# ScalarE in the causal heads: the copy of the last block's transposed weights is put ahead of the swaps of the next head's query rows

## The chip, the cores and the metric

One Trainium2 chip, one of its cores. The metric is device microseconds of one execution of the whole program, taken as the median of several runs. The program is written engine by engine, with semaphores between them; nothing reorders the instructions of an engine's list.

## The reference

The program computes two layers of one block type and one layer of another on a sequence of 512 tokens with 2048 features, in float32. Each layer of the first type has an input projection, a state-space branch, a convolution branch, a differential attention branch, and an output projection. The change lies in the attention branch, which runs once in each of the two layers (DEPTH is 2) and has four heads:

```
q = apply_rope(rmsnorm(q.reshape(b, S, H, 2, D), q_norm_w), cos, sin)
k = apply_rope(rmsnorm(k.reshape(b, S, H, 2, D), k_norm_w), cos, sin)
s = einsum("bqhcd,bkhcd->bhcqk", q_blk, k) * scale        # blocks of 128 queries, causal
p = softmax(where(mask, s, -inf)); w = p[:, :, 0] - lam * p[:, :, 1]
o = einsum("bhqk,bkhe->bqhe", w, v)
o = rmsnorm(o, subln_w) * (1.0 - lambda_init); o * silu(z)
```

The rotary step apply_rope needs, beside each row of q and k, the row 32 places away: x1·c − x2·s and x2·c + x1·s. Those partner rows are what the "swaps" bring.

## The kernel before, in words

The projections are the bulk of the work. Each weight tile of 2048 x 128 is a "unit": SyncE loads it (L2621), GpSimd splits it into a high and a low part in four pieces (L2584 and L2586), and TensorE multiplies it with the 512 tokens in 48 matmuls of 128 x 512 (L433), three per slice of 128 rows. The order of all work on each engine is written out by hand. To keep TensorE busy, the units of the next head are cut into quarters of 12 matmuls, and these are laid between the small steps of attention.

In layer l, heads h = 0, 1, 2 are written as one loop on each engine, and head 3 is written out by itself after it. Each head has four blocks of 128 queries, qb = 0 to 3. For a block, TensorE makes the scores (L655), VectorE masks them and finds the maxima (L2164), ScalarE takes the exponentials (L1313), VectorE makes the weights of the block (L2170 to L2176), TensorE transposes them (L665) into bank 3 or bank 7, ScalarE copies the transposed weights to wT (`turn`, L1320, 128 x 512 for the last block), and TensorE multiplies them with the values (`values`, L676). After the last block, ScalarE squares and copies the head's output (`output`, L1328 and L1330), TensorE adds the squares over the partitions (`finish`, L682), VectorE reads that sum (`mean`, L1782) and scales the head (L2188).

Meanwhile each head prepares q and k of the next one. VectorE normalises q and then k of head h + 1 (L1787 to L1791, then L2132, which signals "unit"). ScalarE waits for each of them and issues four DMAs that swap the rows, 64 KB each (`swap`, L1290: swap(l, h + 1, 0) is q's, swap(l, h + 1, 1) is k's). VectorE makes the cosine part (L2142), then the mean above, then the sine part from the swapped rows and the sum (`rope`, L2148 and L2150), q first.

TensorE's order at the end of a head is: transposes of block 3, the ninth quarter (12 matmuls), values of block 3, the tenth quarter, finish, two quarters more, the transposes of the next head's values (L640), and the scores of the next head. The `values` wait for the copy wT of the block; `finish` waits for the square of `output`.

ScalarE's order at the end of a head is: roots (the reciprocal roots of q and k, L1283), the swap of q, the evacuation of the value unit u1 from its bank to raw[2] (`evac`, L1025), the copy of block 3 (`turn(h, 3)`), the swap of k, `output(h)`. Whatever stands behind a waiting instruction in this list waits too. The issue of a swap's four DMAs takes ScalarE's queue itself; the engine does no other work in that time.

Of the kernel before, what the change touches and what calls it, by code (L numbers as in the profile page):

```python
# [110 lines left out]
def att_after(l, h):  # L111

    if h == 3:
        return [("az", l, 1), ("az", l, 2), ("az", l, 3)]
    return [("k", l, h + 1), ("v", l, h + 1), ("q", l, h + 2) if h < 2 else ("az", l, 0)]
# [90 lines left out]
def chunks(ap):  # L206
    return ap.rearrange("p (c n) -> p c n", n=P)
# [804 lines left out]
def scalar_engine(nc, io, m, s):  # L1012
# [3 lines left out]
    def fence(*name):  # L1016
        act.mark("fence", *name)
        a.wait_ge(*pe.at("fence", *name))
        a.wait_ge(*dve.at("fence", *name))

    def evac(name, dst):
        u = UNIT[name]
        a.wait_ge(*s.unit.at(u))
        a.wait_ge(*act.now())
        a.activation(dst, bank[BANK[u]][:, :], ACT.Copy).then_inc(*act.inc("evac", u))  # L1025

    def rstd(dst, tmp, *name):
        a.wait_ge(*dve.at("ms", *name))
        a.wait_ge(*act.now())
        a.activation(dst, tmp, ACT.Abs_reciprocal_sqrt).then_inc(*act.inc("rs", *name))  # L1030
# [12 lines left out]
    def fetch_x(stage):  # L1043
        for n in range(4):
            at = slice(4 * n, 4 * n + 4)
            a.wait_ge(*dve.at("h_lo", ("out", stage), 4 * n + 3))
            a.dma_start(m.xT[:, at, :], io["xs"][at, :, :].rearrange("a p n -> p a n")).then_inc(*s.xr[n].inc(stage))

    def round_y(stage, lo, hi):
        a.wait_ge(*act.now())  # L1050
        a.activation(flat(m.h_hi[:, lo:hi, :]), flat(m.y[:, lo:hi, :]), ACT.Copy).then_inc(*act.inc("h_hi", stage, lo))
# [218 lines left out]
    def square(l, h, n):  # L1270
        q = m.att
        if h:
            a.wait_ge(*dve.at("qk", l, h - 1, 1))
        a.wait_ge(*act.at("evac", UNIT["qk"[n], l, h]))
        a.wait_ge(*act.now())
        a.activation(q.tq[n][:, :], m.raw[n], ACT.Square).then_inc(*act.inc("sq", l, h, n))

    def roots(l, h):
        q = m.att
        for n in range(2):  # L1280
            a.wait_ge(*dve.at("ms", "qk", l, h, n))
            a.wait_ge(*act.now())
            a.activation(q.tq[n][:, :], q.uq[n][:, :], ACT.Abs_reciprocal_sqrt).then_inc(*act.inc("rs", "qk", l, h, n))  # L1283

    def swap(l, h, n):
        q = m.att
        a.wait_ge(*dve.at("unit", l, h, n))
        for at in (0, 64):
            for dst, src in ((at, at + 32), (at + 32, at)):
                a.dma_start(q.tq[n][dst:dst + 32, :], q.uq[n][src:src + 32, :]).then_inc(*s.half[n].inc("att", l, h))  # L1290

    def attention(l):
        q = m.att
        fence("att", l)

        def values_in(h):
            a.wait_ge(*pe.at("vt", l, h))
            a.wait_ge(*act.now())
            a.activation(q.vtok[:, :, :], chunks(bank[2 if h else 6][:, :]), ACT.Copy).then_inc(*act.inc("vtok", l, h))

        def gate(h):
            if h >= 2:
                a.wait_ge(*dve.at("gated", l, h - 2))
            a.wait_ge(*act.now())
            a.activation(q.tq[h % 2][:, :], m.raw[(3, 0, 1, 2)[h]], ACT.Tanh, scale=0.5).then_inc(*act.inc("silu", "az", l, h))

        def scores(h, qb):
            n, w, b = 4 * h + qb, (qb + 1) * P, qb % 2
            sm = q.sm[b]
            a.wait_ge(*dve.at("max", l, n))  # L1310
            for c in range(2):
                a.wait_ge(*act.now())
                a.activation(q.sc[b][c][:, 0:w], q.sc[b][c][:, 0:w], ACT.Exp, scale=0.125, bias=sm[:, 2 + c:3 + c],  # L1313
                             accum_out=sm[:, 4 + c:5 + c]).then_inc(*act.inc("exp", l, n))

        def turn(h, qb):
            n, b = 4 * h + qb, qb % 2
            a.wait_ge(*pe.at("turn", l, n))
            a.wait_ge(*act.now())
            a.activation(q.wT[b][:, 0:qb + 1, :], chunks((bank[3], bank[7])[b][:, 0:(qb + 1) * P]),  # L1320
                         ACT.Copy).then_inc(*act.inc("wT", l, n))

        def output(h):
            a.wait_ge(*pe.at("values", l, 4 * h + 3))
            if h:
                a.wait_ge(*dve.at("o", l, h - 1))
            a.wait_ge(*act.now())
            a.activation(q.t0[:, :], bank[6][:, :], ACT.Square).then_inc(*act.inc("osq", l, h))  # L1328
            a.wait_ge(*act.now())
            a.activation(m.y[:, 12 + h, :], bank[6][:, :], ACT.Copy).then_inc(*act.inc("oT", l, h))  # L1330

        values_in(0)
        for h in range(3):
            u0, u1, u2 = att_after(l, h)
            scores(h, 0)
            scores(h, 1)
            turn(h, 0)
            square(l, h + 1, 0)
            turn(h, 1)
            scores(h, 2)  # L1340
            evac(u0, m.raw[1])
            square(l, h + 1, 1)
            scores(h, 3)
            turn(h, 2)
            roots(l, h + 1)
            swap(l, h + 1, 0)
            evac(u1, m.raw[2])
            turn(h, 3)
            swap(l, h + 1, 1)
            output(h)  # L1350
            rstd(q.t0[:, :], q.t1[:, :], "att", l, h)
            a.wait_ge(*dve.at("unit", l, h + 1, 0))
            evac(u2, m.raw[0] if h < 2 else m.raw[3])
            values_in(h + 1)
        u0, u1, u2 = att_after(l, 3)
        scores(3, 0)
        a.wait_ge(*dve.at("qk", l, 3, 1))
        gate(0)
        turn(3, 0)
        scores(3, 1)  # L1360
        turn(3, 1)
        evac(u0, m.raw[0])
        scores(3, 2)
        gate(1)
        turn(3, 2)
        scores(3, 3)
        evac(u1, m.raw[1])
        turn(3, 3)
        stage = ("out", l)
        a.wait_ge(*pe.at("read", l, 0))  # L1370
        round_y(stage, 0, 4)
        gate(2)
        output(3)
        a.wait_ge(*pe.at("read", l, 1))
        round_y(stage, 4, 8)
        a.wait_ge(*pe.at("read", l, 2))
        round_y(stage, 8, 12)
        evac(u2, m.raw[2])
        gate(3)
        for h in range(3):  # L1380
            a.wait_ge(*dve.at("gated", l, h))
            round_y(stage, 12 + h, 13 + h)
        rstd(q.t0[:, :], q.t1[:, :], "att", l, 3)
        a.wait_ge(*dve.at("gated", l, 3))
        round_y(stage, 15, 16)
        fetch_x(l)
# [374 lines left out]
    for l in range(DEPTH):  # L1761
        ssd(l)
        conformer(l)
        attention(l)
        out_product(l)
# [1001 lines left out]
```

## Time and profile before

| | us |
|---|---|
| median of 3 runs | 3124.18 (3119.71 to 3124.83) |
| the profiled execution | 3115.12 |
| its span, first to last instruction | 3113.5 |

The profile is of one execution, on the one core. Its times count from the first instruction. Busy time is given per engine: PE is TensorE's matmuls, PEld its weight loads, DVE VectorE, ACT ScalarE, POOL GpSimd, and ACTq the queue in which ScalarE issues DMAs. "Idle before" is time in which an engine had nothing running, with the instruction whose end released it. The column PEclk gives the clock granted to TensorE as a share of 2.4 GHz: 1.00 is that level, and 0.50 is 1.2 GHz. The changed statement is executed six times: heads 0, 1 and 2 in each of two layers. They lie at 480 to 620 us and at 1295 to 1435 us of the span.

### The profile page before, as it was taken

How to read it: one execution, taken by the hardware profiler on the slowest of the kernel's cores; microseconds unless marked ns; L12 is line 12 of the kernel's file. 1: busy time of each engine (PE TensorE's matmuls, PEld its weight loads, DVE VectorE, ACT ScalarE, POOL GpSimd, SP SyncE). 2: the span in 40 equal slices, each digit the busy share in tenths (PEclk: the TensorE clock that was granted, in tenths of full speed). 3: DMA queues.
4: the chain of work that ended last, by engine and by line, in shares of the span. 5: the costliest groups of instructions: out<-in, count | busy, mean ns of one | idle time of the engine just before them, and what ended most of it. 6: DMA issues, size and time to landing. Idle time of an engine off the chain costs nothing.

```text
span 3113.5 us, 39486 instructions
## 1 busy us (share of the span) xinstructions
PE 2999.8 (96%) x15184; PEld 2355.1 (76%) x15184; DVE 1760.7 (57%) x2350; ACT 1000.8 (32%) x1712; POOL 1986.1 (64%) x1860
## 2 busy tenths in 40 slices
PE   8999999999999999999999999999999999899997
PEld 5887777788778878777877777777777777687686
DVE  7645887751474569777217433335787778800512
ACT  6344123320134331334013232324444444411422
POOL 6666676576676656756767555556577776666374
PEclk9999999999999999999999999999999999999998
DMA  5322222233223322222422222222122212242222
GB/s 209 109 102 102 83 100 75 81 141 135 106 85 109 108 83 100 87 78 75 176 104 97 98 71 83 72 83 73 68 70 80 82 69 82 77 146 95 68 86 90
DMA packets 59339, 298.66 MB, mean 96 GB/s; under 512 B 6512, under 2 KB 7408, under 8 KB 29200
## 3 DMA queue, kind: packets, MB, share of 16 engines
q1 hardware_dynamic: 36960, 251.67, 23.0%
q10 hardware_dynamic: 22192, 44.48, 4.2%
q8 instruction: 120, 1.97, 0.3%
q14 instruction: 67, 0.55, 0.1%
HBM read 274.04 MB, written 16.84 MB: 93 GB/s over the span
## 4 chain that ended last, share of the span: by engine, by line
PE 76%; DVE 11%; ACT 5%; POOL 4%; issue 2%; DMA 1%; ACTq 1%; DVEq 0%; POOLq 0%
PE bank L433 66%; POOL w_lo L2586 3%; POOL w_hi L2584 1%; DVE rec_ex L2423 1%; PE bank L777 1%; DMA w_raw<-in_wall 1%; ACT att_sc L1313 1%; PE bank L786 1%; PE bank L794 1%; PE bank L870 1%; DVE rec_lk L2436 1%; DVE att_sc L2164 1%; ACT rec_ex L1576 1%; PE bank L957 1%; PE bank L845 1%
## 5 line engine op out<-in xcount | busy, mean ns | idle before, releaser
L433 PE MATMUL bank<-h_hi,w_lo 128*128 128x512 f32 x3712 | 1503.6, 405 | 25.3 <-POOL w_lo L2586 15.8
L433 PE MATMUL bank<-h_hi,w_hi 128*128 128x512 f32 x3712 | 1456.2, 392 | 0.0
L433 PE MATMUL bank<-h_lo,w_hi 128*128 128x512 f32 x3712 | 1453.7, 392 | 0.0
L2586 POOL TENSOR_TENSOR w_lo<-w_raw,w_hi 128x512 fp32r<-128x512 f32 x928 | 1304.3, 1405 | 77.4
L2584 POOL TENSOR_SCALAR w_hi<-w_raw 128x512 fp32r<-128x512 f32 x928 | 705.0, 760 | 1014.9 <-PE bank L433 926.9
L433 PEld LDWEIGHTS bank<-h_hi,w_lo 128*128 128x128 f32 x3712 | 702.4, 189 | 232.6 <-issue 49.4
L433 PEld LDWEIGHTS bank<-h_hi,w_hi 128*128 128x128 f32 x3712 | 701.1, 189 | 151.2
L433 PEld LDWEIGHTS bank<-h_lo,w_hi 128*128 128x128 f32 x3712 | 702.7, 189 | 147.1 <-issue 10.6
L1025 ACT ACTIVATE raw<-bank 128x512 f32<-128x512 f32 x148 | 88.6, 598 | 393.1 <-PE bank L433 354.1
L2089 DVE SCALAR_TENSOR_TENSOR bank<-cfm_up,par,bank 128x512 f32<-128x512 f32 x232 | 175.4, 756 | 8.3
L1796 DVE TENSOR_TENSOR sumsq<-sumsq,bank 128x512 f32<-128x512 f32 x80 | 55.0, 688 | 179.4 <-ACT bank L1709 145.2
L2250 DVE TENSOR_TENSOR xT<-bank,xT 128x512 f32<-128x512 f32 x32 | 22.1, 692 | 218.6 <-PE bank L433 218.1
L2423 DVE TENSOR_TENSOR rec_ex<-rec_cum 128x512 f32<-128x512 f32 x112 | 131.1, 1170 | 3.8
L1403 ACT ACTIVATE bank<-xT 128x512 f32<-128x512 f32 x32 | 19.3, 602 | 267.7 <-DVE xT L2250 267.7
L1576 ACT ACTIVATE rec_ex<-rec_ex 128x512 f32<-128x512 f32 x112 | 72.5, 647 | 73.2 <-DVE rec_ex L2423 68.9
L1483 ACT ACTIVATE band_sc<-band_sc,band_sm 128x512 f32<-128x512 f32 x64 | 46.3, 723 | 131.4 <-DVE band_sm L2376 130.4
L2434 DVE TENSOR_TENSOR rec_lq<-rec_ex,rec_qs 128x512 f32<-128x512 f32 x56 | 53.8, 961 | 54.2 <-ACT rec_ex L1576 45.1
L2373 DVE CUSTOM_DVE_ANT_0 band_sc<-bank,band_con 128x512 f32<-128x512 f32 x64 | 44.3, 692 | 62.9 <-PE bank L777 56.6
L1994 DVE TENSOR_TENSOR ssd_xdd<-bank,ssd_cur 128x512 f32<-128x512 f32 x16 | 11.1, 692 | 109.4 <-PE bank L535 109.4
L1836 DVE SCALAR_TENSOR_TENSOR h_lo<-xT,par,h_hi 128x512 fp32r<-128x512 f32 x48 | 53.8, 1122 | 30.1 <-ACT h_hi L1055 27.6
L1313 ACT ACTIVATE att_sc<-att_sc,att_sm 128x128 f32<-128x128 f32 (+3 forms) x64 | 36.1, 563 | 69.8 <-DVE att_sm L2167 68.2
L2401 DVE TENSOR_TENSOR xT<-bank,band_gz 128x512 f32<-128x512 f32 x8 | 5.5, 692 | 91.9 <-PE bank L794 91.8
(368 smaller groups left out, 2731.2 us busy)
## 6 DMA issues: line engine op xcount, KB each, us to landing
w_raw<-in_wall SPq DMA_DIRECT2D x230, 1024.0 KB, 4.9
x_scratch<-xT ACTq DMA_DIRECT2D x12, 1024.0 KB, 5.2
xT<-x_scratch ACTq DMA_DIRECT2D x12, 1024.0 KB, 8.9
ssd_abc<-acs_scratch ACTq DMA_DIRECT2D x16, 512.0 KB, 3.7
first_xin<-in_x SPq DMA_DIRECT2D x4, 1024.0 KB, 10.6
out<-last_z SPq DMA_DIRECT2D x4, 1024.0 KB, 4.1
w_raw<-in_wall SPq DMA_DIRECT2D x8, 256.0 KB, 9.8
att_tq<-att_uq ACTq DMA_DIRECT2D x32, 64.0 KB
```

Of the source, the lines that this page charges most:

```text
L433: mm = t.matmul(bank[BANK[u]][:, :], w[:, CS16[k]], h[:, k, :], start=(k == 0 and w is m.w_lo[b]), stop=(k == KT - 1 and w is m.w_hi[b] an ...
L1025: a.activation(dst, bank[BANK[u]][:, :], ACT.Copy).then_inc(*act.inc("evac", u))
L1313: a.activation(q.sc[b][c][:, 0:w], q.sc[b][c][:, 0:w], ACT.Exp, scale=0.125, bias=sm[:, 2 + c:3 + c], accum_out=sm[:, 4 + c:5 + c]).then_i ...
L1483: a.activation(sc[hh][:, :], sc[hh][:, :], ACT.Exp, scale=0.125, bias=sm[:, 2 + hh:3 + hh], accum_out=sm[:, 4 + hh:5 + hh]).then_inc(*act. ...
L1576: a.activation(at, at, ACT.Exp, scale=scale).then_inc(*act.inc("decay", j, n))
L1796: v.tensor_tensor(m.sumsq[:, :], m.sumsq[:, :], sq, ALU.add).then_inc(*dve.inc(*name))
L1836: v.scalar_tensor_tensor(m.h_lo[:, j, :], m.xT[:, j, :], gain(m, stage)[:, j:j + 1], m.h_hi[:, j, :].bitcast(F32), ALU.mult, ALU.subtract) ...
L2089: v.scalar_tensor_tensor(dst, q.up[:, k:k + T], w[:, k:k + 1], acc[:, :], ALU.mult, ALU.add).then_inc(*dve.inc("uc", l, c))
L2423: v.tensor_tensor(halves(ex[:, :, :], d, h, 1 - 2 * d), of, edge, ALU.subtract).then_inc(*dve.inc("diff", j, n))
L2434: v.tensor_tensor(q.lq[b][:, :], ex[:, 1, :], q.qs[:, :], ALU.mult).then_inc(*dve.inc())
L2584: g.tensor_scalar(m.w_hi[b][:, part], m.w_raw[b][:, part], 1.0, 1.0, ALU.mult, ALU.mult).then_inc(*s.hi.inc(u, n))
L2586: g.tensor_tensor(m.w_lo[b][:, part], m.w_raw[b][:, part], m.w_hi[b][:, part].bitcast(F32), ALU.subtract).then_inc(*s.lo.inc(u, n))
```

## The change

One statement moves within the loop over heads 0 to 2 on ScalarE. The copy of block 3 is made before the swap of q is issued and before the value unit is evacuated; the swap of k and `output` stay behind it. Head 3, the other engines, and all waits are as they were.

```
             scores(h, 3)
             turn(h, 2)
             roots(l, h + 1)
+            turn(h, 3)
             swap(l, h + 1, 0)
             evac(u1, m.raw[2])
-            turn(h, 3)
             swap(l, h + 1, 1)
             output(h)
             rstd(q.t0[:, :], q.t1[:, :], "att", l, h)
```

## Rows read from the trace of the kernel before

**Rows 1.** The page: busy time and share of the span of each engine, instructions.
```profile
PE 2999.8 (96%) x15184; PEld 2355.1 (76%) x15184; DVE 1760.7 (57%) x2350; ACT 1000.8 (32%) x1712; POOL 1986.1 (64%) x1860
```
**Rows 2.** The page: shares of the chain by engine; GpSimd's group, busy, mean | idle.
```profile
PE 76%; DVE 11%; ACT 5%; POOL 4%; issue 2%; DMA 1%; ACTq 1%; DVEq 0%; POOLq 0%
...
L2584 POOL TENSOR_SCALAR w_hi<-w_raw 128x512 fp32r<-128x512 f32 x928 | 705.0, 760 | 1014.9 <-PE bank L433 926.9
```
**Rows 3.** Waits of TensorE, whole span: total us, times, longest us.
```profile
PE bank L676 <- ACT att_wT L1320: 9.2, 6, 2.1
```
**Rows 4.** Timeline of TensorE, layer 0, head 1: start, us, ..., [idle before].
```profile
551.18 0.60 PE L665 MATMUL bank<-con,att_sc 128*128 128x128 f32 x4
...
556.59 2.08 PE L676 MATMUL bank<-att_wT,att_vtok 128*128 128x128 f32 x8 [2.06 <-ACT att_wT L1320]
...
561.93 1.02 PE L682 MATMUL bank<-att_t,con 128*128 128x512 f32 x2
```
**Rows 5.** Timeline of ScalarE, the same head.
```profile
552.70 2.45 ACTq L1290 DMA_DIRECT2D att_tq<-att_uq  x4
555.25 0.60 ACT L1025 ACTIVATE raw<-bank 128x512 f32<-128x512 f32 x1 [5.36 <-DVE newton L1787]
555.93 0.60 ACT L1320 ACTIVATE att_wT<-bank 128x512 f32<-128x512 f32 x1
558.10 2.44 ACTq L1290 DMA_DIRECT2D att_tk<-att_uk  x4
560.66 0.60 ACT L1328 ACTIVATE att_t<-bank 128x512 f32<-128x512 f32 x1 [4.13 <-DVE att_rq L2142]
```
**Rows 6.** Timeline of VectorE, the same head.
```profile
557.16 0.90 DVE L2132 SCALAR_TENSOR_TENSOR att_uk<-raw,par,att_tk 128x512 f32<-128x512 f32 x1
...
562.99 0.69 DVE L1782 TENSOR_SCALAR att_t<-bank 128x512 f32<-128x512 f32 x1 [2.23 <-PE bank L682]
...
565.31 0.69 DVE L2148 TENSOR_TENSOR att_tk<-att_tk,con 128x512 f32<-128x512 f32 x1
```
**Rows 7.** Stretches: us, busy (x) of PE, PEld, DVE, ACT, POOL, PEclk, DMA, GB/s.
```profile
554.50:556.50 2.00, 0.02 (x1) 0.00 (x0) 1.97 (x2) 1.16 (x2) 1.92 (x3) 1.00 0.39 98
556.60:559.90 3.30, 3.30 (x12) 3.01 (x13) 3.02 (x4) 0.00 (x0) 3.22 (x3) 0.50 0.09 22
```
**Rows 8.** Timeline of all engines, layer 0, head 0.
```profile
504.83 0.60 PE L665 MATMUL bank<-con,att_sc 128*128 128x128 f32 x4
...
505.02 2.44 ACTq L1290 DMA_DIRECT2D att_tq<-att_uq  x4
...
508.91 1.16 PE L676 MATMUL bank<-att_wT,att_vtok 128*128 128x128 f32 x8 [0.74 <-ACT att_wT L1320]
...
509.55 2.44 ACTq L1290 DMA_DIRECT2D att_tk<-att_uk  x4
...
512.75 1.12 PE L682 MATMUL bank<-att_t,con 128*128 128x512 f32 x2
...
514.70 1.18 DVE L2148 TENSOR_TENSOR att_tq<-att_tq,con 128x512 f32<-128x512 f32 x1
```
**Rows 9.** Timeline of TensorE, layer 1, head 1.
```profile
1369.83 1.16 PE L676 MATMUL bank<-att_wT,att_vtok 128*128 128x128 f32 x8 [1.60 <-ACT att_wT L1320]
1374.57 1.13 PE L682 MATMUL bank<-att_t,con 128*128 128x512 f32 x2 [0.81 <-ACT att_t L1328]
```
**Rows 10.** Stretches elsewhere, columns of rows 7: after an idle, with its row.
```profile
1369.90:1373.70 3.80, 3.80 (x20) 2.99 (x20) 3.63 (x3) 0.00 (x0) 3.72 (x4) 1.00 0.14 35
1703.90:1706.80 2.90, 2.90 (x7) 2.34 (x8) 0.71 (x2) 1.90 (x3) 2.73 (x4) 0.50 0.00 0
2933.60:2937.00 3.40, 3.40 (x15) 2.84 (x16) 1.97 (x3) 1.93 (x3) 3.32 (x4) 1.00 0.02 5
```
**Rows 11.** Timeline of TensorE: the idles ahead of the last two stretches.
```profile
1703.90 0.77 PE L433 MATMUL bank<-h_hi,w_lo 128*128 128x512 f32 x1 [3.85 <-POOL w_lo L2586]
...
2933.52 0.51 PE L433 MATMUL bank<-h_hi,w_lo 128*128 128x512 f32 x1 [2.65 <-ACT last_yo L1744]
```

More of the change, by code:

```diff
@@ L1345, in attention @@
             roots(l, h + 1)
+            turn(h, 3)
             swap(l, h + 1, 0)
             evac(u1, m.raw[2])
-            turn(h, 3)
             swap(l, h + 1, 1)
```

## The prediction

> **What bounds the kernel now.** I read the busy table of the page first: TensorE's matmuls cover 96% of the span, the next engine 64% [rows 1]. The chain that ended last goes 76% over TensorE, and GpSimd, the next in busy time, spends 1014.9 us idle ahead of its splits, nearly all for TensorE [rows 2]. So a microsecond counts only if TensorE stood still in it or ran at a lower clock. The waits of TensorE come next: for the copies wT it waited 9.2 us in six waits, the longest 2.1 us [rows 3]. Those six are the six places of the changed statement, and 9.2 us, 0.3% of the span, looks like what the edit can earn. Whether it does is read from the timelines of TensorE, ScalarE and VectorE side by side.
>
> Take head 1 of layer 0. TensorE's transposes of block 3 end at 551.18 + 0.60 = 551.78. Its ninth quarter is over at 556.59 - 2.06 = 554.53, and then it stands 2.06 us until the copy of 555.93 to 556.53 [rows 4, 5]. ScalarE had been free to copy at 551.78. It stood in front of the swap of q, which could go at 552.70; the issue took 2.45 us, the evacuation 0.60 [rows 5]. After the idle the clock granted to TensorE is 0.50, the level of 1.2 GHz, up to 559.9 [rows 7]. Head 2 of layer 0 (2.05 us) and head 2 of layer 1 (2.06 us) repeat this, with the low level behind each. Head 0 of layer 0 (0.74 us), head 0 of layer 1 (0.73 us) and head 1 of layer 1 (1.60 us) have shorter idles and full clock after them [rows 8 to 10].
>
> **The next gate.** The matmul of `finish` needs the square of `output`. On ScalarE `output` stands behind the swap of k, and the edit does not touch that. In head 1 VectorE ends k's unit at 557.16 + 0.90 = 558.06, the swap of k goes at 558.10 and takes 2.44 us, the square runs from 560.66 to 561.26, and `finish` starts at 561.93 [rows 4 to 6]. None of those instructions depends on the copy wT: the swap of k waits for VectorE alone, VectorE works from sums that TensorE made before block 3 was transposed, and ScalarE is free before 558.10 with or without the edit. So `finish` cannot start before 561.26 plus a hand-over of some 0.07 us, which is 561.33.
>
> How early would TensorE be there? Head 1 of layer 1 gives the work from `values` to `finish` at full clock: 1374.57 - 0.81 - 1369.83 = 3.93 us [rows 9]. Counted from 554.53 that is 558.46. TensorE would then stand until 561.33, which is 2.87 us in place of 2.06 us. The wait is not removed; it moves from `values` to `finish`.
>
> **What each head gains.**
> - Head 1 and head 2 of layer 0, head 2 of layer 1: `finish` moves from 561.93 to 561.33, a gain of 0.60 us each, 1.8 us in all. The low clock between `values` and `finish` made 3.93 us of work into 561.93 - 556.59 = 5.34 us [rows 4], 1.41 us more, but most of it ran out against the square, and so only 0.60 us of it had cost anything.
> - Head 0 of layer 0: `finish` at 512.75, behind the swap of k at 509.55 (2.44 us) and a square of 0.60 us that ends at about 512.7 [rows 8]. Gain 0. Head 0 and head 1 of layer 1 already stand at `finish`, for 0.86 and 0.81 us, on the same square [rows 9]. Gain 0. Their idles at `finish` grow by the 0.73 and 1.60 us taken away earlier, to about 1.6 and 2.4 us.
>
> The Trainium skill, in TensorE: Matmul & The Clock Gate, section Terms, puts the penalty of throttled time at that time multiplied by one less the granted ratio, here half of it. By that rule the three low stretches, some 3.3 us each [rows 7], would cost 5.0 us, and a change that took them away would give 5.0 back. The rows above give 1.8 us, since a gate stood behind the stretch.
>
> **What it costs.** The low clock now lies on the other side of the gate. Today it runs out while `finish` would have waited anyway. After the change the long idle ends at `finish`, and the matmuls behind it are two quarters, the transposes of the values and the scores, with no wait of TensorE in between in any of heads 1 and 2. Each lower stretch there is paid in full: 1.41 us by the pair of heads above, at most half of the 3.3 us [rows 7], 1.65 us. At least 0, if the level stays up. How often does it fall? Four places get an idle of 2.4 to 2.9 us. In the rows idles of 2.06 us (three times) and 3.85 us were followed by 0.50, and 1.60 us and 2.65 us by 1.00 [rows 7, 9 to 11]. I take 8 in 10 for the four: 4 x 0.8 x 1.41 = 4.5 us. Bounds: 0, and 5 x 1.65 = 8.3 us with head 0 of layer 1 taken in.
>
> VectorE's `mean` follows `finish` [rows 6]. At the low level the two passes of `finish` may take some 0.9 us longer than the 1.02 us they show, and start 0.6 us earlier: up to 0.3 us later for VectorE. Its next result for TensorE, the mask of the next head, is not waited for by TensorE in heads 1 and 2 today. Cost 0, bound 0.3 x 4 = 1.2 us.
>
> **Moved edges.** The copy itself stays 0.60 us. In the three heads of the long idles it runs from 551.78 to 552.38, before the swap of q could go at 552.70 [rows 4, 5], and nothing else shifts. In head 0 of both layers the transposes end at 504.83 + 0.60 = 505.43, after q's unit: the copy ends at 506.03, so the four DMAs of q go 1.1 us later, 506.1 to 508.6 in place of 505.02 to 507.46, and the evacuation ends at about 509.3, still ahead of the swap of k at 509.55 [rows 8]. In head 1 of layer 1 the shift is 0.2 us. The rows of q are read at 514.70 [rows 8], 6.1 us after the later issue. For k 4.8 us were enough: the issue ended at 560.54 and the rows were read at 565.31 [rows 5, 6]. So it costs 0; without that cover 1.1 + 1.1 + 0.2 = 2.4 us. The value unit's evacuation is needed by nobody before the transposes of values, two quarters behind `finish`. SyncE's queue loads behind GpSimd's splits, and these behind the ends of TensorE's units, which move by less than 1 us; GpSimd has idle time for that [rows 2]. No wait is added.
>
> **Sum.** -1.8 + 4.5 = +2.7 us. The profiled execution took 3115.12 us with a span of 3113.5, so it would take 3117.8. It was 9.1 us below the median of 3124.18. The terms are differences within the attention heads, so I add them to the median: 3126.9 us. Bounds of the terms: -1.8 with the clock staying up, and -1.8 + 8.3 + 1.2 + 2.4 = +10.1.
>
> **Rivals.**
> - Faster: the six waits really go, with the low clock behind them. Then 9.2 us [rows 3] and 3 x 1.41 = 4.2 us fall away, 13.4 us, to 3110.8. It decides if the square of `output` comes about as much earlier as `values` does. For it speaks only that the waits view names the copy. Against it: the swap of k starts 0.04 us after VectorE's unit in head 1, so ScalarE was not what held it [rows 5, 6]. 4%.
> - Nothing: the idle moves, and TensorE keeps 2.4 GHz behind most of them, as after the 2.65 us idle [rows 10, 11]. The sum is between -1.8 and +1: 3122.4 to 3125.2, middle 3123.8. 24%.
> - Slower: each idle at `finish` is followed by the low level, and in five heads. The place is the two quarters behind `finish`, the price 1.65 us each, from 1.6 us of idle on: -1.8 + 8.3 = +6.5, with `mean` late by 0.3 us in four heads +7.7: 3131.9. For it: the idles get longer than any of the six is now, and three of the six had the low level. Against: 1.60 us kept full clock [rows 10]. 14%.
> - Late rows: the swap of q is held back by the copy, and the ropes of VectorE wait. +2.7 + 2.4 = +5.1, 3129.3. The Trainium skill, in DMA: Bandwidth & Descriptors, section Rules for kernel authors, says to issue a DMA early, compute, and wait late; the edit does the reverse, and by that rule this case would hold. The trace has 6.1 us between issue and use. 4%.
> - The change does not do what it says: the copy waits for TensorE's transposes and so holds the swaps and the k chain. Only if these end after 558 us, and they end at 551.78. Under 1%, and in the slower case.
>
> **How the numbers follow.** The forecast has 53%, with a range of its own of 3124 to 3130. The runs before spread over 5 us themselves, and what a comparison of this kernel can tell from no change is about 0.2%, 6.2 us: 3117.9 to 3130.4. Faster by more needs the first rival, or the spread of the runs: 6%. Slower by more needs the slower case (three quarters of its 14%), late rows at their upper end (1%), or a forecast with its clock stretches at the upper price (9%): 21%. The rest, 73%, is within it. The range for 8 in 10 runs from 3119 to 3132.
>
> **What would show it.** In the profile after, the wait of L676 for the copy should be gone in all six heads, and L682 should wait for the square of L1328 six times, 0.6 to 2.9 us each, some 13 us in total. The swap of k should stay 7 us behind TensorE's transposes in head 1. PEclk should be 0.50 behind `finish` and not ahead of it, in three or four heads. The distance from one head's transposes of block 3 to the next head's should grow by about 1 us where the clock falls. The prediction is wrong if the square of `output` moves earlier against those transposes, or if L682 doesn't wait.

## The result, and the profile after

The changed kernel takes 3129.11 us (median of 20 runs, 3124.38 to 3132.72), and the kernel before 3124.43 us (20 runs, 3119.69 to 3128.20). The ratio is 1.0015, with a 95% interval of 1.0009 to 1.0022: 4.7 us slower, small and clear of zero. Two later comparisons, each with its own runs of the kernel before, gave 1.0013 (1.0004 to 1.0022) and 1.0012 (1.0003 to 1.0021). The profiled execution of the changed kernel took 3128.93 us, with a span of 3127.3.

The waits of TensorE, over the whole span of the changed kernel (total us, times, longest us):

```profile
PE bank L682 <- ACT att_t L1328: 13.0, 6, 2.7
...
PE bank L676 <- DVE att_sm L2172: 1.2, 3, 0.4
```

The wait of L676 for the copy, 9.2 us before [rows 3], has no line left. In its place `finish` (L682) waits for the square of `output`, six times and 13.0 us. It had waited 1.7 us in two places before.

Head 1 of layer 0, on TensorE and then on ScalarE, which answers to [rows 4] and [rows 5], and VectorE's unit of k:

```profile
549.57 0.60 PE L665 MATMUL bank<-con,att_sc 128*128 128x128 f32 x4
552.76 1.05 PE L676 MATMUL bank<-att_wT,att_vtok 128*128 128x128 f32 x8
559.26 1.68 PE L682 MATMUL bank<-att_t,con 128*128 128x512 f32 x2 [2.72 <-ACT att_t L1328]
```

```profile
550.21 0.60 ACT L1320 ACTIVATE att_wT<-bank 128x512 f32<-128x512 f32 x1 [1.94 <-PE bank L665]
550.62 2.45 ACTq L1290 DMA_DIRECT2D att_tq<-att_uq  x4
553.17 0.60 ACT L1025 ACTIVATE raw<-bank 128x512 f32<-128x512 f32 x1 [2.36 <-issue]
556.05 2.44 ACTq L1290 DMA_DIRECT2D att_tk<-att_uk  x4
558.61 0.60 ACT L1328 ACTIVATE att_t<-bank 128x512 f32<-128x512 f32 x1 [4.85 <-issue]
```

```profile
554.43 1.58 DVE L2132 SCALAR_TENSOR_TENSOR att_uk<-raw,par,att_tk 128x512 f32<-128x512 f32 x1
```

All distances from the transposes of block 3 are counted from their start, here and below. The copy runs 0.04 us after the transposes end, and the values start 3.2 us after the transposes in place of 5.4. But the swap of k goes when VectorE's unit is ready (554.43 + 1.58 = 556.01, and the swap at 556.05), as before, and the square stands behind it. `finish` starts 9.69 us after the transposes, where it was 10.75. The clock, in the idle and behind it (columns of rows 7):

```profile
556.60:559.20 2.60, 0.00 (x0) 0.00 (x0) 2.07 (x2) 0.59 (x1) 2.58 (x2) 1.00 0.32 80
559.80:563.10 3.30, 3.30 (x8) 2.22 (x7) 1.98 (x3) 0.67 (x2) 0.72 (x1) 0.50 0.47 129
```

In [rows 7] the 0.50 stood between the values and `finish`. Now it stands behind `finish`, where no gate hides it.

In head 0 of layer 0, ScalarE shows that the copy does not hold back the swap of q as far as was thought:

```profile
503.88 0.60 ACT L1320 ACTIVATE att_wT<-bank 128x512 f32<-128x512 f32 x1 [2.81 <-PE bank L665]
503.89 2.45 ACTq L1290 DMA_DIRECT2D att_tq<-att_uq  x4
```

The four DMAs begin to be issued 0.01 us after the copy begins, and the two run side by side. So it is not true of every moment of an issue that the engine does no other work in it: an operation that was started just ahead of it runs on. The swap of q goes 0.64 us after the transposes in place of 0.19, which is 0.45 us later and not 1.1.

For the whole stage I take the stretch from the `finish` of head 0 to that of head 3 in each layer. The profile before has 140.8 and 138.2 us:

```profile
512.70:653.50 140.80, 135.34 (x609) 103.24 (x609) 101.70 (x174) 50.76 (x100) 80.72 (x75) 0.98 0.23 76
1328.10:1466.30 138.20, 133.58 (x609) 101.65 (x610) 99.33 (x174) 50.75 (x100) 79.81 (x74) 0.99 0.23 77
```

and the profile after 141.8 and 139.1:

```profile
511.10:652.90 141.80, 135.08 (x608) 102.57 (x609) 100.43 (x174) 50.71 (x100) 80.05 (x75) 0.98 0.23 75
1326.50:1465.60 139.10, 133.22 (x608) 101.20 (x609) 99.25 (x174) 50.71 (x100) 80.69 (x75) 0.99 0.23 77
```

From the starts of the matmuls that is +2.0 us in this pair. But 0.8 us of it is only the starting point: `finish` of head 0 in layer 1 came 8.87 us after its transposes before and 8.12 us after the change, where the issue of the swap of k ahead of it took 3.41 and 2.67 us. Counted from the transposes of head 0 to those of head 3, both layers together grew from 282.1 to 283.2 us. The spans differ by 13.8 us, and all of that and a little more lies behind the attention of layer 1, where the code is the same: from the last `finish` of attention to the end it was 1647.2 us before and 1661.7 after. TensorE took 1583.9 and 1591.6 us there for the same 8563 matmuls, and stood idle for the rest, 63.3 and 70.1 us. Over the profiles of this study the tail runs from 1645 to 1662 us, whatever the kernel. So one pair of profiles cannot carry a difference of 5 us, and the stage lengths are compared over several.

### The profile page after: what moved, and what is told of

The parts are those of the page before. It is cut to its first block, busy times and chain, and to the rows that moved or that the text cites. A ratio compares the mean times of both kernels' runs of the same rounds, so it can differ in the third digit from the quotient of the medians.

```text
span 3127.3 us, 39486 instructions
## 1 busy us (share of the span) xinstructions
PE 3007.0 (96%) x15184; PEld 2361.1 (75%) x15184; DVE 1762.0 (56%) x2350; ACT 1000.5 (32%) x1712; POOL 1981.1 (63%) x1860
## 4 chain that ended last, share of the span: by engine, by line
PE 73%; DVE 15%; ACT 6%; POOL 3%; issue 2%; DMA 1%; ACTq 1%; DVEq 0%; POOLq 0%
PE bank L433 64%; POOL w_lo L2586 2%; DVE rec_ex L2423 1%; PE bank L777 1%; POOL w_hi L2584 1%; ACT att_sc L1313 1%; PE bank L786 1%; PE bank L794 1%; DVE rec_lk L2436 1%; DVE rec_cum L2288 1%; DVE rec_lq L2434 1%; DVE att_sc L2164 1%; DMA w_raw<-in_wall 1%; DVE bank L1890 1%; DVE newton L1789 1%
## 5 line engine op out<-in xcount | busy, mean ns | idle before, releaser
L2436 DVE TENSOR_TENSOR rec_lk<-rec_ex,rec_kd 128x512 f32<-128x512 f32 x56 | 59.2, 1058 | 1.9
## 6 DMA issues: line engine op xcount, KB each, us to landing
w_raw<-in_wall SPq DMA_DIRECT2D x8, 256.0 KB, 10.1
```

The lines of the kernel that those rows point to most:

```text
L2436: v.tensor_tensor(halves(q.lk[b][:, :], 0, h, 0), halves(ex[:, :, :], 0, h, 0), halves(kd[:, :, :], 0, h, 1), ALU.mult).then_inc(*dve.inc( ...
```

## The experiments

Theory A: `finish` is gated by the swap of k ahead of it in ScalarE's list; the idle moves there, and the change costs what the half clock behind it costs. Rival B: the later swaps of q, or something outside the stage, cost it. Rival D: a gate behind that gate, in VectorE's list. Rivals C and E belong to single runs and come with them.

The stages of all profiles, each a sum over both layers: from `finish` of head 0 to `finish` of head 3 (starts of L682), and from the transposes of block 3 of head 0 to those of head 3. The stretches at 0.50 in the stage are counted, one of twice the length as two. The last column is the difference of the medians from the kernel before, timed in the same comparison.

| kernel | `finish` to `finish`, us | transposes to transposes, us | stretches at 0.50 | timed, us |
|---|---|---|---|---|
| before, two profiles | 278.9, 277.4 | 282.1, 280.1 | 3, 0 | |
| changed, three profiles | 280.9, 282.2, 286.1 | 283.2, 284.5, 288.2 | 3, 3, 5 | +4.7, +3.3, +2.8 |
| `heads0` | 278.9 | 281.4 | 1 | +1.2 |
| `fill`, `fill2` | 277.7, 277.7 | 279.8, 279.8 | 0, 0 | +2.8, +0.7 |
| `mid`, `mid2` | 276.5, 277.6 | 279.0, 280.1 | 0, 0 | -1.8, -2.9 |
| `out_only` | 279.9 | 281.9 | 3 | -3.9 |
| `out_first` | 281.9 | 281.9 | 3 | +2.0 |
| `dve_late` | 289.0 | 289.0 | 7 | +8.7 |
| `later` | 288.5 | 291.3 | 5 | +11.5 |

Head by head the stage comes apart into few values. From the transposes of block 3 to those of the next head, in the kernels that leave TensorE's list and `output` as they were, and in the filled one (us):

| | head 1 | head 2 |
|---|---|---|
| full clock, swap of k 6.5 us after the transposes | 46.4 to 46.5 | 47.1 |
| full clock, swap of k 6.9 us after | 46.9 to 47.0 | 47.6 |
| swap at 6.9 us, one stretch at 0.50 ahead of the gate (before) | 47.4 | 48.1 |
| swap at 6.5 us, one stretch at 0.50 behind `finish` (changed) | 47.8 | 48.7 to 48.8 |

Ahead of the gate such a stretch costs 0.5 us, behind `finish` it costs 1.3 us in head 1 and 1.65 us in head 2. Why the swap of k comes at one of two distances is told in the last section. In the third profile of the changed kernel two heads have both the later swap and the stretch behind `finish`, and take 48.2 and 49.2 us: the prices add up. Outside the table lie a head of `heads0` in which the issue of k's DMAs took longer, and two heads of that third profile, in which the low clock began ahead of `finish` (in one of them it lasted twice as long).

The stages differ in one more wait, 1.3 us of TensorE for VectorE's weights, at the transposes of an early block of head 1 in layer 1 (L665, released by `att_sc` L2176). The second and third profile of the changed kernel, `fill`, `fill2` and `out_only` have it. Neither profile of the kernel before has it, nor the first of the changed one, `heads0`, `mid` or `mid2`. What brings it is open.

**A second look at both kernels.**

> The changed kernel once more, for a second profile and on the chip of the others: 3129 us, 4.7 above before. Theory A: idles at L682 of about 13.0 us in all, PEclk 0.50 behind finish in three or four of the five heads with long idles. The finish of the last head in each layer lies about 1 us later against that of head 0 than in the profile of before, as in the first profile of the changed kernel.

> The changed kernel a third time, beside the two above on one chip: 3127 to 3129 us, idles at L682 of 13 us, stages together 281 to 282 us, three or more stretches at 0.50 in them.

> The kernel before once more, for a second profile. Theory A: the stretch from the finish of head 0 to that of head 3 is 138 to 141 us in each layer, some 2 us less in both together than in the two profiles of the changed kernel. Rival E (the first profile of the kernel before is an uncommon execution): its tail behind the attention of layer 1 lasted 1647 us, against 1655 to 1662 in five profiles of kernels whose code is the same there; a second one has 1655 or more, and that difference has nothing to do with the change.

The changed kernel: 3126.44 and 3119.78 us against 3123.18 and 3116.96 before. The idles at L682 were 12.8 and 14.2 us. Of the twelve long idles (2.7 to 3.2 us) in the three profiles, ten were followed by 0.50 or ended in it. The third profile missed its expectation: its stage is 286.1 us and not 281 to 282, with five stretches at 0.50, the wait at L665, and a swap of k that came late in three of its four heads 1 and 2. The second profile of before took 3124.45 us, and its stage is

```profile
512.70:652.40 139.70, 132.55 (x609) 100.32 (x609) 101.69 (x174) 50.67 (x100) 80.55 (x75) 1.00 0.23 76
1326.10:1463.70 137.60, 132.13 (x609) 100.13 (x610) 99.28 (x174) 50.71 (x100) 80.08 (x74) 1.00 0.24 77
```

at full clock throughout, though the same 2.05 us idles stand in it. Its head 1 shows what the first profile hid:

```profile
551.10 0.60 PE L665 MATMUL bank<-con,att_sc 128*128 128x128 f32 x4
556.50 1.16 PE L676 MATMUL bank<-att_wT,att_vtok 128*128 128x128 f32 x8 [2.05 <-ACT att_wT L1320]
561.23 1.12 PE L682 MATMUL bank<-att_t,con 128*128 128x512 f32 x2 [0.84 <-ACT att_t L1328]
```

`finish` stands 0.84 us at the gate, 10.13 us after the transposes, the time that the prediction gave as the earliest. With three stretches at 0.50 the kernel before lost 1.5 us in the stage, 0.5 us each: the gate hid the rest. Rival E holds in what matters: with the same code, the tail took 1647 us in the first profile and 1659 in the second, so a difference of that size needs no change to come about. It was not an uncommon tail, though: five other profiles (the third of the changed kernel, `heads0`, `mid2`, `out_only`, `later`) have 1645 to 1649 us.

**The idle filled with work.** On the changed kernel, ahead of `finish`, on TensorE (the new wait keeps them from bank 4 until VectorE has read it):

```
             quarters(us, 9, 10)
+            t.wait_ge(*dve.at("masked", l, 4 * h + 3, 1))
+            for _ in range(11 if h else 3):
+                t.matmul(bank[4][:, :], m.h_hi[:, 0, 0:P], m.h_hi[:, 0, :], start=True, stop=True)
             finish(h)
```

> The changed kernel, with matmuls of no use (128 x 512, into a bank that nothing reads then, 3 of them in head 0 and 11 in heads 1 and 2 of each layer) laid on TensorE where it stands idle ahead of finish, 0.7 us and 2.5 us. The gate of finish stays where it is; TensorE only stays at work in front of it. Theory A (the clock is what the change costs): PEclk behind finish is 1.00 in all heads, the idles at L682 fall from 13.0 us to under 2 us, and the time falls by three to four times 1.4 us, to about 3124.5, no slower than the kernel before. Rival B (the cost lies elsewhere: swaps of q issued 0.4 to 1.1 us later, or the rest of the kernel): the time stays at 3129, or rises by the added matmuls.

> The changed kernel with the unused matmuls ahead of finish once more, for a second profile and a narrower interval: its first profile had the clock at 1.00 in all of both attention stages, 138.9 us from the finish of head 0 to that of head 3 in each, against 140.5 to 141.8 and 139.1 to 141.7 in the changed kernel, but its median was only 0.5 us below the changed kernel's. Theory A (the clock is the cost): both stages together again near 278 us, no low clock in them, and over both sets of runs 3 to 4 us below the changed kernel. Rival (the low clock is not the cost, the stage lengths of one profile are chance): stages near 281 us, and no difference in the medians.

TensorE, head 1 of layer 0 in the first of the two, and the stage in the second:

```profile
558.16 2.65 PE L722 MATMUL bank<-h_hi 128*128 128x512 f32 x11
561.04 1.13 PE L682 MATMUL bank<-att_t,con 128*128 128x512 f32 x2 [0.23 <-ACT att_t L1331]
```

```profile
511.00:649.90 138.90, 137.08 (x631) 104.68 (x632) 100.93 (x174) 50.73 (x100) 81.13 (x75) 1.00 0.23 77
1324.30:1463.10 138.80, 137.01 (x631) 104.61 (x632) 100.49 (x174) 50.69 (x100) 81.10 (x75) 1.00 0.23 77
```

With 50 useless matmuls added, the stage is 3.2 to 8.4 us shorter than in the changed kernel, and equal to the kernel before at full clock (277.7 against 277.4, or 279.8 against 280.1 between transposes). Heads 1 and 2 take 1.3 and 1.65 us less than with the half clock. Within the stage, theory A is shown: the change takes nothing of weight from its length and adds the half clock. (The equality is of sums: the filled kernel has the wait of 1.3 us at L665, and its swap of k came early in all of heads 1 and 2, 0.45 us each.) For the whole program the timed medians say it less well: 0.5 and 2.1 us below the changed kernel of the same comparison, where some 4 were expected, and 2.8 (ratio 1.0011, 1.0002 to 1.0020) and 0.7 us (1.0000, 0.9991 to 1.0008) above the kernel before. The executions of one kernel spread over some 7 to 14 us, and eleven of them leave the median uncertain by about 3. So that the half clock is all of the 3 to 5 us of the whole program is not shown.

**The copy moved one place.**

```
             roots(l, h + 1)
             swap(l, h + 1, 0)
+            turn(h, 3)
             evac(u1, m.raw[2])
-            turn(h, 3)
             swap(l, h + 1, 1)
```

> The kernel before with the copy of block 3 moved one place only: behind the swap of q, ahead of the evacuation of the value unit. In heads 1 and 2 the idle of 2.06 us at the values becomes 1.4 us, and finish, which still goes at the end of the swap of k plus the square, gets an idle of some 0.8 to 1.5 us. Theory A: both idles are short, the clock stays at 1.00, finish is at its gate: 2 to 3 us faster than before, 3122. Rival B (later swaps of q cost): the swap of q isn't later here, so it equals before, 3124.4. Rival C (every microsecond taken from the wait of the values is gained): 0.68 us in six heads, 3120.3.

> The copy between the swap of q and the evacuation once more: its first median was 1.8 us below the kernel before, within the interval. Theory A: no idle over 1.5 us, clock 1.00 behind the heads, stages together near 276.5 us, 1 to 2 us below before. Rival: a chance difference, and this time it is at or above the kernel before.

TensorE in head 1 of layer 0:

```profile
554.03 1.16 PE L676 MATMUL bank<-att_wT,att_vtok 128*128 128x128 f32 x8 [0.90 <-ACT att_wT L1320]
559.47 1.12 PE L682 MATMUL bank<-att_t,con 128*128 128x512 f32 x2 [1.51 <-ACT att_t L1328]
```

The idle is cut in two, no part over 1.53 us, and neither profile has a stretch at 0.50 in the stage. `finish` still stands at its gate, here 9.7 us after the transposes, as in the changed kernel, and 10.1 us where the swap of k came late. So rival C, by which all that is taken from the wait of the values is gained, does not hold. The medians are 3121.39 against 3123.18 (0.9995, 0.9987 to 1.0004) and 3114.07 against 3116.96 (0.9995, 0.9986 to 1.0004): twice 2 to 3 us lower, and each interval holds no change. Against the changed kernel of the same comparisons it is 5.1 and 5.7 us faster, and resampling the runs leaves both clear of zero (1.8 to 8.1 and 2.5 to 8.3 us). Nearly the same microseconds of idle (11.7 and 12.6 us at L676 and L682 together, against 12.8 and 14.2), placed otherwise, make that difference.

**The change in head 0 alone.**

> The kernel before, with the change in head 0 of each layer alone. There the swaps of q go 1.1 us later, and finish is gated as before. Theory A: 0 within 1 us, 3123 to 3125, waits of L676 down by 1.5 us, those of L682 up by as much. Rival B (late swaps of q are the cost): all of the 3 to 5 us of the change is here, 3127 to 3129.

3124.78 against 3123.57 us, ratio 0.9995 (0.9985 to 1.0005); medians and ratio point opposite ways, and the interval ends at +1.6 us, below the 3 to 5 us of rival B. The waits were 8.2 us at L676 and 5.1 us at L682, against 9.2 and 3.9 in the second profile of before. The swap of q goes 0.45 us later here (0.64 us after the transposes in place of 0.19, the copy running beside its issue), and nothing follows in head 0. Rival B falls as far as the swaps of q go. A delay of the 1.1 us that was expected has not been tested, and a cost outside the stage is excluded only as far as the timed medians go.

**`output` ahead of the swap of k.** On top of the change, on ScalarE:

```
             evac(u1, m.raw[2])
+            output(h)
             swap(l, h + 1, 1)
-            output(h)
```

> The changed kernel, and on ScalarE output (square and copy of the head's result) ahead of the swap of k, in heads 0 to 2. Now nothing slow stands ahead of the square. Theory A (finish is gated by the swap of k ahead of it in ScalarE's list): both waits go, L676 for the copy and L682 for the square, with the low clock behind them; finish starts about 6.7 us after the transposes of block 3 in head 1 in place of 9.7 us; against the changed kernel 13.0 us of idle and some 4 us of low clock, together 17 us, so 3112, and 12 us faster than the kernel before. Rival D (finish or the next head is gated by something else right behind, VectorE's mean or rope): a new wait of TensorE of 2 to 3 us a head on VectorE appears, and the time is 3120 or more.

Both waits went, and `finish` came 6.8 us after the transposes in every head: theory A's gate is the right one. But the time was 3125.21 us (ratio 1.0007, 0.9998 to 1.0016), not 3112. The waits of TensorE have a new line:

```profile
PE bank L655 <- DVE att_sm L2164: 11.6, 8, 2.5
```

and in head 1 the scores of the next head's second block waited for VectorE, whose list shows why:

```profile
570.25 1.60 PE L655 MATMUL bank<-att_rk,att_rq 64*128 64x256 f32 x4 [2.53 <-DVE att_sm L2164]
```

```profile
557.92 1.65 DVE L2142 TENSOR_TENSOR att_rk<-att_uk,con 128x512 f32<-128x512 f32 x1
559.69 0.69 DVE L1782 TENSOR_SCALAR att_t<-bank 128x512 f32<-128x512 f32 x1
560.48 1.50 DVE L2148 TENSOR_TENSOR att_tq<-att_tq,con 128x512 f32<-128x512 f32 x1
...
569.80 0.29 DVE L2164 CUSTOM_DVE_ANT_0 att_sc<-bank,con 128x128 f32<-128x128 f32 x1 [0.17 <-DVE xT L2188]
```

From the unit of q to these masks VectorE has no idle over 0.2 us. In the kernel before it stood idle 2.2 us, ahead of `mean` [rows 6]. So VectorE's list was only some 2 us a head shorter than what ScalarE's gate allowed, and rival D holds.

**VectorE's scaling moved behind the next head's first block, on top of that.**

```
         for h in range(3):
             scores(h, 0)
+            if h:
+                finish(h - 1)
             scores(h, 1)
```

This is VectorE's list, where `finish` is its scaling of the head (L1787 to L2188). `finish(h)` is taken from the end of the loop, and `finish(2)` put behind `scores(3, 0)`.

> The kernel with the copy first and output ahead of the swap of k, and on VectorE the scaling of head h (finish, L1787 to L2188, 3 to 5 us) moved behind the first block's masks and weights of head h + 1. In the run without this last move TensorE waited for the masks, 11.6 us at L655, up to 2.5 us a head. Theory (VectorE's list is the gate behind the gate of ScalarE): that wait goes to near 0, no idle over 1 us stays at L676, L682 and L655 in heads 1 and 2, the low clock there is gone; against before 9.2 + 1.7 us of waits and 4 us of low clock: 3124 - 13 = 3111. Rival (VectorE is full: the scaling put later delays block 1's masks and weights by as much): the wait moves on to the transposes L665 or the scores of block 2, and the time is 3120 or more.

3132.24 us, ratio 1.0023 (1.0014 to 1.0031). The wait of L655 fell from 11.6 to 2.4 us, and the values now waited for VectorE, 14.6 us in six waits, up to 3.4:

```profile
580.02 0.49 PE L676 MATMUL bank<-att_wT,att_vtok 128*128 128x128 f32 x2 [3.42 <-DVE att_sm L2172]
```

The theory that a place in VectorE's list was the matter falls. The work itself fills VectorE here, and what is moved back holds up the next block.

**`finish` a quarter later on TensorE, with the change.**

```
             quarters(us, 9, 10)
+            if h:
+                quarters(us, 10, 11)
             finish(h)
-            quarters(us, 10, 12)
+            quarters(us, 11 if h else 10, 12)
```

> The changed kernel, and on TensorE finish of heads 1 and 2 stands a quarter (12 matmuls, 2.75 us) later, so that the idle of 2.7 us ahead of it holds work that has to be done anyway. Theory A: finish starts at the same time after the transposes of block 3 (9.7 to 10 us), the idles at L682 in heads 1 and 2 go (4 x 2.7 us), and the clock stays at 1.00; but one quarter less stands between finish and the scores of the next head, and VectorE's masks then come 1 to 1.5 us late: a new wait of L655 of 1 to 1.5 us in four heads. Net 4 x 1.4 to 4 x 1.7 us and the low clock, against the changed kernel 9 us: 3119. Rival (VectorE doesn't gate): 14 us, 3114. Rival B (the idle at finish is not what costs): 3127 to 3129.

3135.08 us (6 runs), ratio 1.0035 (1.0024 to 1.0047), against an expected 3119: a plain miss. The profiled execution was the fastest of the six, 3122.48 us, but its stage is 11 us longer than that of the kernel before at full clock. The same head:

```profile
561.67 1.13 PE L682 MATMUL bank<-att_t,con 128*128 128x512 f32 x2 [0.47 <-ACT att_t L1330]
566.94 0.49 PE L655 MATMUL bank<-att_rk,att_rq 64*128 64x128 f32 x4 [0.94 <-DVE att_rk L2152]
572.91 1.29 PE L655 MATMUL bank<-att_rk,att_rq 64*128 64x256 f32 x4 [2.53 <-DVE att_sm L2166]
```

The quarter moved ahead of `finish` had been the cover of VectorE's chain behind it. TensorE waited 10.7 us for the masks and 3.7 us for the ropes, and five stretches at 0.50 followed.

**`output` ahead of the swap of k, without the change.**

> The kernel before with output alone moved ahead of the swap of k; the copy stays behind the swap of q and the evacuation. The idle at the values stays (9.2 us in six), and finish no longer waits for the swap of k: it comes 3.9 us after the values at full clock, 5.3 us at half. But output, 1.2 us, now holds the swap of k back where the values end after VectorE's unit of k. Theory (gates one behind another: copy, swap of k, VectorE's list): L682 does not wait, the gain is at most the 1.7 us that L682 waited and 0.6 us a head, and VectorE's masks take some of it: 3121 to 3125. Rival (the gate at finish is what bounds the stage, so that this edit alone pays): 3118 or less.

3113.09 against 3116.96 us, ratio 0.9992 (0.9983 to 1.0001). The kernel before was some 7 us faster in this comparison than the expectations took it to be, so they are read as differences: theory +1 to -3 us, rival -6 or more. The measured -3.9 us lies between them. L682 waits no more, L676 waits 9.3 us. In its profile the stage is 279.9 us long with three stretches at 0.50, no shorter than before's. The median is lower by more than the stage shows and less than the interval can tell from nothing. Whether this edit pays is open. It and the copy one place up are the two versions measured below the kernel before, neither clear of it.

## Why the prediction was right, and where it was off

The forecast was 3126.9 us, +2.7, with 3119 to 3132 as its range, and 73% for no change within 0.2%. The measured 3129.1 lies in the range, +4.7 us or 0.15%.

- The moved wait: right. Six waits and "some 13 us" at L682 were forecast, and six waits of 13.0 us came. That the sum agrees so well is partly luck: by its single terms it was 13.4 us, with 2.87 us in three heads and 2.4 in a fourth, where all four showed 2.72, and with 1.6 us in head 0 of layer 1, which showed 1.15.
- The place of the half clock: right. Ten of twelve long idles were followed by it, where 8 in 10 had been taken. How often it falls after the shorter idles of 2.05 us differs between executions: in three places of the first profile of before and in none of the three of the second, in one of four in `heads0`, in three of three in `out_only`. In the stage of the two kernels, `heads0`, `mid` and `out_only`, no idle of 0.7 to 1.7 us was followed by it.
- Its price: 1.41 us was taken from a pair of heads. In the first profile after, `finish` to the next transposes of block 3 took 597.33 - 559.26 = 38.07 us in head 1 of layer 0 and 1409.99 - 1373.23 = 36.76 in head 1 of layer 1, which kept full clock: 1.31 us. In head 2 it is 1.65 us (48.8 against 47.1 in `fill`). The rule of the Trainium skill (TensorE: Matmul & The Clock Gate, section Terms), the throttled time multiplied by one less the granted ratio, gives an estimate of 1.65 us for the 3.3 us stretch here. It is right in head 2 behind `finish`, a little high in head 1, and far too high ahead of the gate, where the two profiles of before show 0.5 us each.
- The gain at the gate: mis-sized. `finish` was to move from 10.75 to 10.15 us behind the transposes, 0.60 us in three heads. In the first two profiles after it moved to 9.69 in these heads, 1.06 us. The step that failed was "the swap of k waits for VectorE alone", taken with a fixed time for VectorE: the swap of k goes 6.48 or 6.92 us behind the transposes, and the square moves with it. The prediction named a square that comes earlier against the transposes as a sign that it is wrong. That sign appeared, but by 0.44 us and not by the 3 us or so that make the waits go, as in `out_first`. In three heads of the third profile the swap came late and `finish` at 10.16, as forecast.
- The baseline of that term: also off. The 1.8 us were a gain against a profile in which all three idles of 2.06 us had been followed by the half clock. Where they are not, as in the second profile of before, there is nothing of it to gain. With no term of -1.8, the sum would have been +4.5 us, nearer to the +4.7, +3.3 and +2.8 measured.
- Head 0 of layer 1: a gain of 0 was forecast. Its transposes to those of head 1 took 45.66 us before and 45.15 after, as the issue of k's DMAs took 3.41 us before and 2.67 after; the forecast had no term for that. The second profile of before has 3.11 us and 45.33. Why the issue takes longer there is open.
- The rows of q: they go 0.45 us later and not 1.1, since the copy runs beside the issue. `heads0` has the same delay and shows no cost. The 2.4 us priced for it without a cover were more than twice too much.
- VectorE's room was given as a bound of 1.2 us, without a number for the room. TensorE's wait for the masks is 0.7 us in one place in both kernels. But the wait of 1.3 us at L665, which two of the three profiles of the changed kernel have and neither of before, is also one for VectorE, and whether the change brings it is open. VectorE proved to be the next gate once ScalarE's was taken away.
- The distance from one head's transposes to the next was to grow by about 1 us where the clock falls. It grew by 0.3 us in head 1 of layer 0 and 0.7 us in head 2 of both layers.

The faster rival (4%) asked that the square come earlier with the values. `out_first` makes it do so, and its 13.4 us did not come even then, since VectorE's list is nearly as long as TensorE's in this stage. What the filler leaves open: its stage is as short as that of the kernel before, and its timed medians lie 0.7 and 2.8 us above. Against the changed kernel the stage is 3.2 to 8.4 us shorter and the medians only 0.5 and 2.1. The uncertainty of the medians, about 3 us, covers most of this, but a part of the 3 to 5 us may lie outside the stage.

## What to carry to other kernels

Before a wait is taken away, look for the next wait of the same engine in the same stage, and ask who releases it and whether the edit moves that one. If it doesn't, the idle only travels. And where an idle lands matters: in front of a gate, most of a half clock behind the idle is hidden (0.5 us was left of 1.3 to 1.65), and two idles of 1 and 1.5 us cost less than one of 2.7. When a stage is balanced between two engines, test a reordering by the length of the stage over several profiles, since one pair can differ by more outside it than the edit is worth.

## What the runs showed of the hardware

An instruction of VectorE and one of GpSimd that start within some hundredths of a microsecond of each other settle into one of two outcomes. In the profile before, head 1 of layer 0, and in the profile after, the same head (VectorE and GpSimd):

```profile
551.46 1.21 DVE L2132 SCALAR_TENSOR_TENSOR att_uq<-raw,par,att_tq 128x512 f32<-128x512 f32 x1
...
551.50 0.62 POOL L2584 TENSOR_SCALAR w_hi<-w_raw 128x512 fp32r<-128x512 f32 x1 [7.51 <-PE bank L433]
```

```profile
549.83 0.75 DVE L2132 SCALAR_TENSOR_TENSOR att_uq<-raw,par,att_tq 128x512 f32<-128x512 f32 x1
...
549.90 1.16 POOL L2584 TENSOR_SCALAR w_hi<-w_raw 128x512 fp32r<-128x512 f32 x1 [7.53 <-PE bank L433]
```

One of the two takes its short time (0.75 or 0.62 us) and the other a long one (about 1.2 us). VectorE starts first by 0.048 us in the one and 0.066 us in the other. The 0.45 us travel down VectorE's chain to the swap of k and to `finish`.

The fourteen profiles hold 49 such pairs of these two instructions, started within 0.1 us of each other. VectorE starts first in all. In the 22 in which it leads by 0.040 to 0.048 us, it takes the long time, and in the 27 in which it leads by 0.049 to 0.070 us, the short one, with no exception. That the start decides it is my reading of the times, and no run here set the start on purpose.

Both outcomes occur in both kernels, but not equally often. In heads 1 and 2, VectorE is the short one in 3 of 16 places where the copy stands behind the evacuation (before twice, `heads0`, `out_only`), in 4 of 8 in `mid` and `mid2`, and in 17 of 20 in the changed and the filled kernel. So the 0.44 us by which `finish` comes earlier may well be an effect of the change; how it would shift the two starts by some hundredths of a microsecond is not shown.

The issue of four DMAs of 64 KB by ScalarE takes 2.44 us in most places and up to 3.5 us in some (3.41 in the profile before, head 0 of layer 1). An activation that was started just ahead of it runs beside it, as the copy of head 0 shows.
